# Sixteen landing places, two query tiles by channel and five weight places at the head of a two-layer trunk kernel

## The chip, the cores and the metric

One Trainium2 chip, all 8 cores. Each core runs the same program on its own stretch of tokens; the cores don't talk to each other. The time is the device time of the slowest core, in microseconds. Before the change it was 1019.15 us (median of 3 runs, 1017.01 to 1019.72).

## The reference

A trunk of two layers over x (1024 tokens, 1024 channels), with a conditioning vector c. All is float32.

```
c_act = silu(c)
for l in (0, 1):
    sh_m, sc_m, gt_m, sh_f, sc_f, gt_f = split(c_act @ ada_w[l] + ada_b[l], 6)
    h = rmsnorm(x, norm_g[l,0]) * (1 + sc_m) + sh_m
    y = retention(h) if l == 0 else swa_sink_attention(h, shared k and v)
    x = x + (1 + gt_m) * rmsnorm(y, norm_g[l,1])
    h = rmsnorm(x, norm_g[l,2]) * (1 + sc_f) + sh_f
    x = x + (1 + gt_f) * rmsnorm(conv_ffn(h), norm_g[l,3])
    if l == 0: shared k, v from adaln(x, kv_norm_g, kv_shift, kv_scale) @ kv_w
```

The retention layer projects h to queries, keys, values and a gate (4 heads; query and key width 256, value width 512), turns queries and keys by rotary tables, weights the scores by a decay, and multiplies the normed result by silu(gate). What the change touches is the start: silu(c), the first two modulation vectors (the scale sc_m and the shift sh_m of layer 0), the modulated norm of x, and the query and gate projections.

## The kernel before

Each core owns 130 tokens of the output and works on a window of 260 tokens (W, positions PRIOR = 764 to 1024 of its own copy of x, channels on the partitions, 8 channel tiles of 128). The 764 tokens ahead of the window only matter as keys and values of the retention layer.

**The stream.** All weights come as tiles of 128 x 1024 float32 (0.524 MB, "512.0 KB" in the profile) in one fixed order, STREAM. Two kinds matter here. A "unit" is a tile of a modulation matrix, transposed: VectorE multiplies it by silu(c), spread over all partitions (c_row), and sums along the row, which gives one column (128 channels) of a modulation vector (`units`, L1236). A weight tile serves 24 matmuls. The order is 16 units (8 for sc_m of layer 0, then 8 for sh_m), 8 query tiles (N_Q = 0 to 7), 16 gate tiles (N_G = 8 to 23), then the key tiles (N_K) with further units between. SyncE issues all stream transfers on its own queue (L412), and before each one waits until the earlier user of the same landing place is done. Up to the value stage there are three landing places (PLACES, the entry `(0, 3)`); later stages have five and seven, in memory that is free by then.

**Splitting weights.** Every weight tile is split in a rounded part (ScalarE, L882) and a remainder (VectorE, L1253); the split pair goes into one of NW = 3 places. A product is three matmuls (L422 to L424: high x high, high x low, low x high), so a tile of 8 channel tiles against 260 tokens is 24 matmuls. `feed(n)` does the splits up to tile n; ScalarE first waits until TensorE is done with the tile three before.

**The head.** ScalarE issues the transfers of c (spread to all partitions by the transfer), the x window, the tables, cols and pos, then runs silu(c) (L894) and the squares of the window (L896). TensorE sums the squares (L469), and a short chain through VectorE, GpSimd (the power -0.5, L1710) and TensorE spreads 1/rms over the partitions into bank 6. VectorE works through 6 + 1 + 9 units around it, forms `amul` = (1 + sc_m) g, and then per channel tile k: `token_tmp` (x times amul times 1/rms, L1309), ScalarE's `tokens_hi` (adds the shift and rounds, L913), `token_lo` (the remainder, L1315). TensorE's first query tile waits per k for that.

**Queries.** Tiles 0 to 7 in order, two per head; after each head VectorE turns it with qtab (L1326 to L1333, `rotate_q`). Between them TensorE sums the squares of the 768 key tokens in two halves (`key_squares`, L488, after tiles 3 and 5), each after ScalarE squared half of the keys' x (L919). The keys' x comes in two transfers, issued by ScalarE (`keys_in`, L906): the first within the loop over k, the second after the first head is rounded. qtab (L901) is issued after 15 units; ktab (L939), the mask table and the store of the position bias (bias_dram, L944) later in this stage.

**Gates.** Tiles 8 to 23 (f = 0 to 15): ScalarE applies silu (L952) and stores the result to DRAM (L954). From f = 3 on the 764 key tokens are modulated beside them, in `TOKEN_STEPS`: `token_tmp` and `token_lo` on VectorE, `tokens_hi` on ScalarE. The key stage follows; its first tile waits per channel tile for the key tokens.

The order on every engine is written out by hand. The listing below shows the functions that the diff touches.

## Time and profile before

| | |
|---|---|
| time of three runs | 1017.01, 1019.15, 1019.72 us |
| the profiled execution's own time | 1020.02 us |
| its span (core 1, the slowest) | 1018.2 us |
| spans of the eight cores | 1005.9 to 1018.2 us |
| mean granted TensorE clock by core | 0.932 to 0.939 |
| TensorE matmul busy | 909.4 us, 89% |
| VectorE, ScalarE, GpSimd busy | 705.1, 442.2, 171.8 us |
| moved by transfers | 192.88 MB, mean 189 GB/s |

The profile is of one execution on its slowest core. Matmuls are pipelined, so a busy TensorE isn't TensorE at its peak; a granted clock of 0.5 is 1.2 GHz, 1.0 is 2.4 GHz. An idle time in brackets at the end of a row is the time the engine sat before the instruction, and what ended it. Transfers of SyncE's queue stand as q1, those of ScalarE's queue as q10.

### The profile page before, as it was taken

To read this page: it belongs to the slowest core of one execution; us is meant where nothing else is said; L and a number is where in the kernel's file an instruction comes from. 1 tells how busy PE (TensorE), PEld (TensorE's weight loads), DVE (VectorE), ACT (ScalarE), POOL (GpSimd) and SP (SyncE) were. 2 spreads that over 40 slices of the span, in tenths; PEclk is the share of its full clock that TensorE was granted. 3 is DMA by queue.
4 is the path that set the end of the run, shared out by engine and by line. 5 is a ranking of instruction groups with operands and counts; after the bars stand their busy time and mean duration, and the time that the engine had idled before them with its cause. 6 is when DMAs were issued, how large, how long until landed. Compare 5 with 4: busy or idle time off the path is not lost.

```text
span 1018.2 us, 16496 instructions; the slowest of 8 cores (1005.9 to 1018.2 us)
## 1 busy us (share of the span) xinstructions
PE 909.4 (89%) x6616; PEld 837.0 (82%) x6616; DVE 705.1 (69%) x1092; ACT 442.2 (43%) x797; POOL 171.8 (17%) x144
## 2 busy tenths in 40 slices
PE   2189789999999989997999999999997879999896
PEld 1078788888899989987979999999786447999896
DVE  2665465877668778876667776788578625899853
ACT  1144352222313223323446666534355534898762
POOL 0000000000000001210245445411000000255422
PEclk9579899999999999889999999999998559999999
DMA  8886763333378799669916666699525004578670
GB/s 224 243 273 168 204 189 106 104 103 104 100 222 269 231 299 292 209 215 268 327 48 188 186 185 182 195 301 333 195 83 163 21 5 160 168 264 261 229 238 22
DMA packets 58915, 192.88 MB, mean 189 GB/s; under 512 B 6101, under 2 KB 13655, under 8 KB 58583
## 3 DMA queue, kind: packets, MB, share of 16 engines
q1 hardware_dynamic: 48384, 176.18, 54.1%
q10 hardware_dynamic: 10455, 15.65, 6.1%
q8 instruction: 52, 0.85, 0.3%
q14 instruction: 24, 0.20, 0.1%
HBM read 188.08 MB, written 3.73 MB: 188 GB/s over the span
## 4 chain that ended last, share of the span: by engine, by line
PE 45%; DVE 23%; DMA 17%; issue 6%; ACT 6%; POOL 2%; ACTq 1%; SPq 0%; DVEq 0%; POOLq 0%
DMA raw<-in_stream 17%; PE ps L422 11%; PE ps L423 10%; PE ps L424 10%; DVE w_split L1253 8%; DVE raw L1236 4%; ACT w_split L882 3%; PE ps L428 3%; PE ps L429 2%; PE ps L661 2%; PE ps L838 2%; PE ps L461 2%; PE ps L781 1%; POOL w_split L1720 1%; DVE conv L1599 1%
## 5 line engine op out<-in xcount | busy, mean ns | idle before, releaser
L1253 DVE TENSOR_TENSOR w_split<-raw,w_split 128x1024 fp32r<-128x1024 f32 x194 | 248.4, 1285 | 99.6 <-ACT w_split L882 98.9
L882 ACT ACTIVATE w_split<-raw 128x1024 fp32r<-128x1024 f32 x224 | 234.9, 1053 | 158.8 <-DMA raw<-in_stream 113.3
L1236 DVE SCALAR_TENSOR_TENSOR raw<-raw,c_row 128x1024 f32<-128x1024 f32 x112 | 153.5, 1380 | 41.6 <-DMA raw<-in_stream 41.1
L422 PE MATMUL ps<-tokens,w_split 128*128 128x260 f32 (+1 forms) x448 | 148.5, 331 | 33.3 <-DVE w_split L1253 28.6
L423 PE MATMUL ps<-tokens,w_split 128*128 128x260 f32 (+1 forms) x448 | 145.6, 325 | 0.0
L424 PE MATMUL ps<-tokens,w_split 128*128 128x260 f32 (+1 forms) x448 | 145.3, 324 | 0.0
L1720 POOL TENSOR_TENSOR w_split<-raw,w_split 128x1024 fp32r<-128x1024 f32 x30 | 72.5, 2418 | 425.5 <-ACT w_split L882 425.4
L422 PEld LDWEIGHTS ps<-tokens,w_split 128*128 128x128 f32 x448 | 89.0, 199 | 42.3 <-DVE w_split L1253 30.8
L422 PE MATMUL ps<-h_layer,w_split 128*128 128x260 f32 x384 | 109.8, 286 | 1.8 <-POOL h_layer L1739 0.9
L423 PE MATMUL ps<-h_layer,w_split 128*128 128x260 f32 x384 | 108.5, 283 | 0.0
L424 PE MATMUL ps<-h_layer,w_split 128*128 128x260 f32 x384 | 108.5, 283 | 0.0
L423 PEld LDWEIGHTS ps<-tokens,w_split 128*128 128x128 f32 x448 | 89.0, 199 | 5.8
L424 PEld LDWEIGHTS ps<-tokens,w_split 128*128 128x128 f32 x448 | 88.8, 198 | 5.6
L428 PE MATMUL ps<-h_layer,w_split 128*128 128x260 f32 x352 | 88.2, 292 | 0.9 <-DVE w_split L1253 0.9
L429 PE MATMUL ps<-h_layer,w_split 128*128 128x260 f32 x352 | 86.6, 283 | 0.0
L422 PE MATMUL ps<-scores,w_split 128*128 128x260 f32 (+1 forms) x256 | 72.8, 284 | 5.5 <-DVE w_split L1253 5.5
L422 PEld LDWEIGHTS ps<-h_layer,w_split 128*128 128x128 f32 x384 | 72.3, 188 | 3.7 <-issue 1.9
L424 PE MATMUL ps<-scores,w_split 128*128 128x260 f32 (+1 forms) x256 | 72.3, 282 | 0.0
L424 PEld LDWEIGHTS ps<-h_layer,w_split 128*128 128x128 f32 x384 | 72.3, 188 | 0.0
L423 PE MATMUL ps<-scores,w_split 128*128 128x260 f32 (+1 forms) x256 | 72.2, 282 | 0.0
L423 PEld LDWEIGHTS ps<-h_layer,w_split 128*128 128x128 f32 x384 | 72.2, 188 | 0.0
L428 PEld LDWEIGHTS ps<-h_layer,w_split 128*128 128x128 f32 x352 | 66.3, 188 | 2.0 <-DVE w_split L1253 1.4
(202 smaller groups left out, 2003.1 us busy)
## 6 DMA issues: line engine op xcount, KB each, us to landing
raw<-in_stream SPq DMA_DIRECT2D x328, 512.0 KB, 5.1
raw<-in_xt SPq DMA_DIRECT2D x8, 512.0 KB, 5.8
x_keys<-in_x ACTq DMA_DIRECT2D x2, 1528.0 KB, 10.5
gs_dram<-spare ACTq DMA_DIRECT2D x16, 130.0 KB, 2.7
silu_g<-gs_dram ACTq DMA_DIRECT2D x1, 2080.0 KB, 11.9
x_keys<-in_x ACTq DMA_DIRECT2D x1, 1040.0 KB, 17.1
qtab<-in_qtab ACTq DMA_DIRECT2D x1, 1040.0 KB, 8.9
bias_dram<-bias_row ACTq DMA_DIRECT2D x1, 1040.0 KB, 13.3
```

What stands on the lines that cost most here:

```text
L422: pe.matmul(o, wh, xh, start=first, stop=False)
L423: pe.matmul(o, wh, xl, start=False, stop=False)
L424: return pe.matmul(o, wl, xh, start=False, stop=last)
L428: pe.matmul(o, wh, x, start=first, stop=False)
L429: return pe.matmul(o, wl, x, start=False, stop=last)
L461: last = pe.matmul(to[0:QB, j:j + 1], squares[:, k, QB * j:QB * j + QB], mean_d[:, 0:1], start=(i == 0), stop=(i == len(tiles) - 1))
L661: pe.matmul(bank(5)[:, 0:3 * P], ident, tab[:, 0:3 * P], start=True, stop=True)
L838: last = pe.matmul(bank(4 + b)[HD * half:HD * half + HD, 0:W], vtok[0:rows, j, b, P * t + HD * half:P * t + HD * half + HD], pT[0:rows, g ...
L882: act.activation(w_r[:, m % NW, 0, :], landed(act, PLACE[m]), ACT.Copy).then_inc(w_hi, 1)
L1236: v.scalar_tensor_tensor(r, r, 1.0, c_row, ALU.mult, ALU.mult, accum_out=mods[:, u:u + 1]).then_inc(unit_used, 1)
L1253: v.tensor_tensor(w_r[:, m % NW, 1, :], landed(v, PLACE[m]), w_r[:, m % NW, 0, :].bitcast(F32), ALU.subtract).then_inc(raw_used, 1)
L1720: gp.tensor_tensor(w_r[:, m % NW, 1, :], landed(gp, PLACE[m]), w_r[:, m % NW, 0, :].bitcast(F32), ALU.subtract).then_inc(raw_used_pool, 1)
```

## The change

The first 16 units get landing places of their own, in the memory where the tokens (H) stand later, so SyncE issues them without a wait. The query and gate stages up to f = 11 have five weight places instead of three (place 3 and the new place 7 are the two halves of ktab's memory); from f = 12 on the three old ones. ktab is therefore loaded by ScalarE at f = 12. SyncE's queue now starts with the x window, and takes cols and pos after the fourth and the sixth unit. The stream order is 8 units, query tiles 0 and 1, 8 units, the other tiles.

c arrives on one partition only; ScalarE takes its silu there, TensorE spreads it over the partitions with two matmuls against a row of ones, and ScalarE copies it back. 1/rms is multiplied into x ahead of the shift (two VectorE operations of 4 x 260 columns). The shift's eight columns are then finished one by one: per channel tile k VectorE does one unit, adds its bias, ScalarE makes the modulated tile (Identity with scale and bias, then a rounding Copy), VectorE the remainder, and TensorE does the six matmuls of query tiles 0 and 1 with channel tile k. The remaining query tiles run as before. qtab is issued after k = 3, the first half of the keys' x after k = 5, and the small product of the position bias goes behind query tile 3 into bank 6.

```diff
-UNITS_BEFORE = {N_Q: 2 * KT, N_V: 11}
+FIRST = 2
+UNITS_BEFORE = {N_Q: KT, N_Q + FIRST: KT, N_V: 11}
...
-PLACES = [(PLACE[N_UP0], 7), (PLACE[N_XT + 2], 5), (0, 3)]
+KTAB_PLACES = (3, 7)
+UNIT_PLACES = 8
+N_KTAB = N_G + 12
+PLACES = [(PLACE[N_UP0], range(7)), (PLACE[N_XT + 2], range(5)), (PLACE[N_KTAB], range(3)), (0, (0, 1, 2, 3, 7))]
 def _places():
     last, count, made = {}, {}, []
     for i in range(len(STREAM)):
-        n = next(b for start, b in PLACES if i >= start)
-
-        r = min(range(n), key=lambda r: last[r] + 8 * (STREAM[last[r]][0] == "tokens") if r in last else -1)
+        if STREAM[i][0] == "unit" and STREAM[i][1] < 2 * KT:
+            made.append((UNIT_PLACES + STREAM[i][1], 0, None))
+            continue
+        those = next(b for start, b in PLACES if i >= start)
+
+        r = min(those, key=lambda r: last[r] + 8 * (STREAM[last[r]][0] == "tokens") if r in last else -1)
         made.append((r, count.get(r, 0), last.get(r)))
         count[r] = count.get(r, 0) + 1
         last[r] = i
@@ -127,6 +134,7 @@
 RAW = _places()
+KTAB_USERS = [max(i for i in range(PLACE[N_KTAB]) if RAW[i][0] == place) for place in KTAB_PLACES]
...
-            view("raw5", q_at, 2080, 1024), view("raw6", q_at, 3104, 1024)]
+            view("raw5", q_at, 2080, 1024), view("raw6", q_at, 3104, 1024),
+            view("raw7", ktab_at, 0, 1024)] + [
+            view(f"raw_first{u}", ha_at, 1024 * u, 1024) for u in range(2 * KT)]
...
+            sp.dma_start(x_k[:, :, PRIOR:S], x_d[:, :, PRIOR:S]).then_inc(x_in[0], 16)
             for i in range(len(STREAM)):
                 place, before, earlier = RAW[i]
                 if earlier is not None:
                     used(sp, earlier)
-                elif place in (3, 4):
+                if i >= PLACE[N_XT + 2] and place in (3, 4):
                     sp.wait_ge(k_lo, 2 * RH)
-                elif place >= 5:
+                elif place in (5, 6) and earlier is None:
                     sp.wait_ge(r_mul, RH)
                 sp.dma_start(raw_places[place], pieces[i]).then_inc(raw_in[place], 16)
+                if i == 3:
+                    sp.dma_start(cols, cols_d).then_inc(tabs_in, 16)
+                if i == 5:
+                    sp.dma_start(pos, pos_d).then_inc(tabs_in, 16)
...
-            pe.wait_ge(tabs_in, 48)
+            pe.wait_ge(ones_set, 2)
+            pe.wait_ge(c_silu, 1)
+            for half in range(2):
+                last = pe.matmul(bank(half), spare[0:1, 0:P], c_row[0:1, 512 * half:512 * half + 512], start=True, stop=True)
+            last.then_inc(c_spread, 1)
+
+            pe.wait_ge(tab_in, 16)
...
+            ws = [w_ready(N_Q + i) for i in range(FIRST)]
+            pe.wait_ge(c_ready, 1)
+            for k in range(KT):
+                pe.wait_ge(hw_lo, k + 1)
+                for i, (wh, wl) in enumerate(ws):
+                    last = three(bank(i)[:, 0:W], wh[:, k, :], wl[:, k, :], H[:, k, PRIOR:S],
+                                 H[:, k, S + PRIOR:2 * S], k == 0, k == KT - 1)
+                    if k == KT - 1:
+                        last.then_inc(w_done, 1)
+            for n in range(N_Q + FIRST, N_G):
                 h, t = (n - N_Q) // 2, (n - N_Q) % 2
                 wh, wl = w_ready(n)
                 if h >= 2:
                     pe.wait_ge(q_rot, h - 1)
-                if n == 2:
-                    pe.wait_ge(row_copied, 1)
                 for k in range(KT):
-                    if n == N_Q:
-                        pe.wait_ge(hk_lo, k + 1)
                     last = three(bank(2 * (h % 2) + t)[:, 0:W], wh[:, k, :], wl[:, k, :], H[:, k, PRIOR:S],
                                  H[:, k, S + PRIOR:2 * S], k == 0, k == KT - 1)
                 last.then_inc(w_done, 1)
+                if n == 3:
+                    pe.wait_ge(hot_in, 32)
+                    pe.matmul(bank(6)[0:QH, 0:ML], rel[0:33, 0:QH], hot[0:33, :], start=True, stop=True).then_inc(row_done, 1)
...
-            act.dma_start(c_row, c_d.to_broadcast([P, D])).then_inc(c_in, 16)
-            act.dma_start(x_k[:, :, PRIOR:S], x_d[:, :, PRIOR:S]).then_inc(x_in[0], 16)
-            act.dma_start(tab[:, 0:T_MASK], tab_d[:, 0:T_MASK]).then_inc(tabs_in, 16)
-            act.dma_start(cols, cols_d).then_inc(tabs_in, 16)
-            act.dma_start(pos, pos_d).then_inc(tabs_in, 16)
-            act.wait_ge(ones_set, 1)
+            act.dma_start(c_row[0:1, :], c_d).then_inc(c_in, 16)
+            act.dma_start(tab[:, 0:T_MASK], tab_d[:, 0:T_MASK]).then_inc(tab_in, 16)
+            act.wait_ge(c_in, 16)
+            act.activation(c_row[0:1, :], c_row[0:1, :], ACT.Silu).then_inc(c_silu, 1)
+            act.wait_ge(c_spread, 1)
+            act.activation(c_row, bank(0, 2), ACT.Copy).then_inc(c_ready, 1)
+            act.wait_ge(x_in[0], 16)
+            act.activation(sq_w, x_k[:, :, PRIOR:S], ACT.Square).then_inc(sq_done, 1)
...
+            def window_hi(k):
+
+                act.wait_ge(sh_set, k + 1)
+                act.wait_ge(xr_done, k + 1)
+                if k >= 4:
+                    act.wait_ge(hw_lo, k - 3)
+                act.activation(hw_tmp[:, k % 4, :], sq_w[:, k, :], ACT.Identity, scale=amul[:, k:k + 1],
+                               bias=mods[:, MOD["sh_m0"] + k:MOD["sh_m0"] + k + 1]).then_inc(hw_tmp_out, 1)
+                act.wait_ge(hw_tmp_out, k + 1)
+                act.activation(H[:, k, PRIOR:S], hw_tmp[:, k % 4, :], ACT.Copy).then_inc(hw_hi, 1)
...
+            feed(N_Q + FIRST - 1)
             for k in range(KT):
-                tokens_hi(k)
-                if k in (1, 4):
-                    feed(N_Q + k // 4)
+                window_hi(k)
+                if k == 3:
+                    act.dma_start(qtab, qtab_d).then_inc(qtab_in, 16)
                 if k == 5:
                     keys_in(0)
-            feed(N_Q + 2)
+            feed(N_Q + FIRST)
             query_hi(0)
             keys_in(1)
             key_squares(0)
+            act.wait_ge(row_done, 1)
+            act.activation(brow[0:QH, :], bank(6)[0:QH, 0:ML], ACT.Copy).then_inc(row_copied, 1)
             query_hi(1)
             key_squares(1)
-            act.dma_start(ktab, ktab_d).then_inc(ktab_in, 16)
...
+                if f == N_KTAB - N_G:
+                    for i in KTAB_USERS:
+                        used(act, i)
+                    act.dma_start(ktab, ktab_d).then_inc(ktab_in, 16)
...
-            units(6)
+            units(5)
...
-            units(9)
+            units(2)
+            v.wait_ge(tabs_in, 32)
+            used(v, STREAM.index(("unit", KT - 1)))
+            link(v.tensor_tensor(mods[:, 0:KT], mods[:, 0:KT], cols[:, C_ADAB:C_ADAB + KT], ALU.add))
             link(gain(amul, "sc_m0", norm_at(0, 0)))
             v.wait_ge(rs_spread, 1)
-
-            def token_place(i):
-                k = i % KT
-                if i < KT:
-                    return hw_tmp[:, k % 4, :], slice(PRIOR, S), bank(6)[:, 0:W]
-                return ring[:, k % 4, 0:PRIOR], slice(0, PRIOR), rs_k[:, 0:PRIOR]
-
-            def token_tmp(i):
-                tmp, tok, rs = token_place(i)
-                k = i % KT
-                v.scalar_tensor_tensor(tmp, x_k[:, k, tok], amul[:, k:k + 1], rs, ALU.mult, ALU.mult).then_inc(hk_tmp, 1)
-
-            def token_lo(i):
-                tmp, tok, _ = token_place(i)
-                k = i % KT
-                v.wait_ge(hk_hi, i + 1)
-                v.scalar_tensor_tensor(H[:, k, S + tok.start:S + tok.stop], tmp,
+            for half in range(2):
+                ks = slice(4 * half, 4 * half + 4)
+                v.tensor_tensor(sq_w[:, ks, :], x_k[:, ks, PRIOR:S], bank(6)[:, 0:W].unsqueeze(1).to_broadcast([P, 4, W]),
+                                ALU.mult).then_inc(xr_done, 4)
...
+            def window_lo(k):
+                v.wait_ge(hw_hi, k + 1)
+                v.tensor_tensor(H[:, k, S + PRIOR:2 * S], hw_tmp[:, k % 4, :], H[:, k, PRIOR:S].bitcast(F32),
+                                ALU.subtract).then_inc(hw_lo, 1)
+
+            for k in range(KT + 1):
+                if k < KT:
+                    u = KT + k
+                    units(1)
+                    used(v, STREAM.index(("unit", u)))
+                    v.tensor_tensor(mods[:, u:u + 1], mods[:, u:u + 1], cols[:, C_ADAB + u:C_ADAB + u + 1],
+                                    ALU.add).then_inc(sh_set, 1)
+                if k == 0:
+                    feed(N_Q + FIRST - 1)
+                if k > 0:
+                    window_lo(k - 1)
...
-            for i in range(KT + 1):
-                if i < KT:
-                    token_tmp(i)
-                if i > 0:
-                    token_lo(i - 1)
-                if i in (2, 5):
-                    feed(N_Q + i // 5)
-            feed(N_Q + 2)
+            feed(N_Q + FIRST + 1)
```

## Rows read from the trace of the kernel before

**Rows 1.** The page: the chain that ended last, shares of the span by line

```profile
DMA raw<-in_stream 17%; PE ps L422 11%; PE ps L423 10%; PE ps L424 10%; DVE w_split L1253 8%; DVE raw L1236 4%; ACT w_split L882 3%; PE ps L428 3%; PE ps L429 2%; PE ps L661 2%; PE ps L838 2%; PE ps L461 2%; PE ps L781 1%; POOL w_split L1720 1%; DVE conv L1599 1%
```

**Rows 2.** Windows: stretch, us, busy PE, PEld, DVE, ACT, POOL, clock, DMA share, GB/s

```profile
40.00:50.00 10.00, 0.00 (x0) 0.00 (x0) 6.96 (x15) 1.67 (x3) 0.00 (x0) 0.50 0.78 220
...
110.00:120.00 10.00, 6.72 (x40) 6.72 (x41) 5.53 (x5) 4.93 (x7) 0.00 (x0) 0.66 0.69 234
```

**Rows 3.** Transfers in 0 to 50 us: the total, then queue, packets, MB, share

```profile
DMA packets 4230, 11.56 MB, mean 231 GB/s; under 512 B 411, under 2 KB 1724, under 8 KB 4208
...
q1 hardware_dynamic: 2500, 9.13, 62.7%
q10 hardware_dynamic: 1730, 2.43, 19.4%
```

**Rows 4.** Waits of SyncE's queue, 0 to 200 us: total, times, longest

```profile
SPq L412 <- DVE raw L1236: 50.8, 20, 13.5
```

**Rows 5.** Timeline of the head: start us, us, engine, line, operation, idle before

```profile
44.89 1.23 DVE L1236 SCALAR_TENSOR_TENSOR raw<-raw,c_row 128x1024 f32<-128x1024 f32 x1 [2.12 <-DMA raw<-in_stream]
...
50.22 1.23 DVE L1253 TENSOR_TENSOR w_split<-raw,w_split 128x1024 fp32r<-128x1024 f32 x1
...
52.55 0.48 DVE L1315 SCALAR_TENSOR_TENSOR tokens<-spare,mods,tokens 128x260 fp32r<-128x260 f32 x1
52.67 0.51 ACT L913 ACTIVATE tokens<-spare,mods 128x260 fp32r<-128x260 f32 x1 [0.28 <-DVE spare L1309]
...
54.55 1.06 ACT L882 ACTIVATE w_split<-raw 128x1024 fp32r<-128x1024 f32 x1 [1.36 <-DMA raw<-in_stream]
54.56 0.40 ACTq L906 DMA_DIRECT2D x_keys<-in_x  x1
```

**Rows 6.** Timeline of TensorE's matmuls, two pairs in a row

```profile
61.72 0.42 PE L424 MATMUL ps<-tokens,w_split 128*128 128x260 f32 x1
61.94 0.42 PE L422 MATMUL ps<-tokens,w_split 128*128 128x260 f32 x1
...
63.91 0.28 PE L423 MATMUL ps<-tokens,w_split 128*128 128x260 f32 x1
64.03 0.28 PE L424 MATMUL ps<-tokens,w_split 128*128 128x260 f32 x1
```

**Rows 7.** Timeline of the query stage: first and last rotation, the first squares

```profile
64.42 0.43 DVE L1326 TENSOR_TENSOR turned<-ps,qtab 128x260 f32<-128x260 f32 x1 [3.61 <-PE ps L424]
...
67.39 2.76 ACT L919 ACTIVATE key_squares<-x_keys 128x3072 f32<-128x3072 f32 x1
...
70.73 4.68 PE L488 MATMUL ps<-key_squares,tab 128*128 128x384 f32 x14
...
92.75 0.43 DVE L1326 TENSOR_TENSOR turned<-ps,qtab 128x260 f32<-128x260 f32 x1 [4.74 <-PE ps L424]
```

**Rows 8.** Transfers of 50 to 60 us by queue, and landing of x_keys' transfers

```profile
q10 hardware_dynamic: 365, 1.62, 59.8%
q1 hardware_dynamic: 380, 1.36, 35.0%
...
DMA to landing us min/median/max: 10.1/11.0/17.1
```

**Rows 9.** Gate stage: timeline of ScalarE, TensorE's wait in 100 to 130 us, chain

```profile
94.90 0.66 ACTq L944 DMA_DIRECT2D bias_dram<-bias_row  x1
...
110.86 1.06 ACT L882 ACTIVATE w_split<-raw 128x1024 fp32r<-128x1024 f32 x1 [9.29 <-DMA raw<-in_stream]
...
PE ps L422 <- DVE w_split L1253: 5.3, 1, 5.3
...
96.03 14.75 DMA raw<-in_stream
```

**Rows 10.** Transfers of 90 to 115 us: count, KB each, median us to landing

```profile
raw<-in_stream SPq DMA_DIRECT2D x5, 512.0 KB, 11.3
bias_dram<-bias_row ACTq DMA_DIRECT2D x1, 1040.0 KB, 13.3
```

More of the change, by code:

```diff
@@ L312, in trunk @@
         rsk_done, zero_set = sem("rsk_done"), sem("zero_set")
+        c_silu, c_spread, xr_done = sem("c_silu"), sem("c_spread"), sem("xr_done")
+        sh_set, hw_tmp_out, hw_hi, hw_lo, tab_in = (sem(n) for n in ("sh_set", "hw_tmp_out", "hw_hi", "hw_lo", "tab_in"))
         lo_out, u_sum, y_sum = sem("lo_out"), sem("u_sum"), sem("y_sum")
@@ L470, in _ @@
             last.then_inc(st_used, 1)
-            pe.wait_ge(hot_in, 32)
-            pe.wait_ge(ones_set, 1)
-            pe.matmul(bank(2)[0:QH, 0:ML], rel[0:33, 0:QH], hot[0:33, :], start=True, stop=True).then_inc(row_done, 1)
             pe.wait_ge(ms_row_out, 1)
@@ L490, in key_squares @@
                 last.then_inc(st_used, 1)
-            for n in range(N_Q, N_G):
+            ws = [w_ready(N_Q + i) for i in range(FIRST)]
[8 more added lines that the diff above has]
+            for n in range(N_Q + FIRST, N_G):
                 h, t = (n - N_Q) // 2, (n - N_Q) % 2
@@ L515, in _ @@
                     pe.wait_ge(g_silu, f - 3)
+                elif f == 2:
+                    pe.wait_ge(row_copied, 1)
                 elif f == 0:
@@ L542, in key_block @@
                         if h == 0 and b == 0 and t == 0:
-                            pe.wait_ge(hk_lo, KT + k + 1)
+                            pe.wait_ge(hk_lo, k + 1)
                         last = three(bank(2 * b + t), wh[:, k, :], wl[:, k, :], H[:, k, tok],
@@ L906, in keys_in, with tokens_hi @@
                 act.dma_start(x_k[:, ks, 0:PRIOR], x_d[:, ks, 0:PRIOR]).then_inc(x_in[1 + half], 16)
-            def tokens_hi(i):
-                part, k = i // KT, i % KT
-                act.wait_ge(hk_tmp, i + 1)
-                src, tok = (hw_tmp[:, k % 4, :], slice(PRIOR, S)) if part == 0 else (ring[:, k % 4, 0:PRIOR], slice(0, PRIOR))
-                act.activation(H[:, k, tok], src, ACT.Identity,
+            def window_hi(k):
[7 more added lines that the diff above has]
+                act.activation(H[:, k, PRIOR:S], hw_tmp[:, k % 4, :], ACT.Copy).then_inc(hw_hi, 1)
+            def tokens_hi(k):
+                act.wait_ge(hk_tmp, k + 1)
+                act.activation(H[:, k, 0:PRIOR], ring[:, k % 4, 0:PRIOR], ACT.Identity,
                                bias=mods[:, MOD["sh_m0"] + k:MOD["sh_m0"] + k + 1]).then_inc(hk_hi, 1)
@@ L1238, in units @@
                     united[0] += 1
-                    if u % KT == KT - 1:
+                    if u % KT == KT - 1 and u > 2 * KT:
                         used(v, i)
@@ L1286, in gain @@
                 return v.scalar_tensor_tensor(dst, mods[:, m:m + KT], 1.0, cols[:, g_at:g_at + KT], ALU.add, ALU.mult)
+            v.memset(spare[0:1, 0:P], 1.0).then_inc(ones_set, 1)
             v.memset(rel[0:64, :], 1.0).then_inc(ones_set, 1)
+            v.memset(zeros.bitcast(F32), 0.0).then_inc(zero_set, 1)
             v.wait_ge(c_ready, 1)
-            v.memset(zeros.bitcast(F32), 0.0).then_inc(zero_set, 1)
-            units(6)
+            units(5)
             v.wait_ge(st_used, 1)
@@ L1316, in token_lo, with token_tmp @@
+            def token_tmp(k):
+                v.scalar_tensor_tensor(ring[:, k % 4, 0:PRIOR], x_k[:, k, 0:PRIOR], amul[:, k:k + 1], rs_k[:, 0:PRIOR],
+                                       ALU.mult, ALU.mult).then_inc(hk_tmp, 1)
+            def token_lo(k):
+                v.wait_ge(hk_hi, k + 1)
+                v.scalar_tensor_tensor(H[:, k, S:S + PRIOR], ring[:, k % 4, 0:PRIOR],
                                        mods[:, MOD["sh_m0"] + k:MOD["sh_m0"] + k + 1],
-                                       H[:, k, tok].bitcast(F32), ALU.add, ALU.subtract).then_inc(hk_lo, 1)
+                                       H[:, k, 0:PRIOR].bitcast(F32), ALU.add, ALU.subtract).then_inc(hk_lo, 1)
@@ L1366, in _ @@
                 for step, k in TOKEN_STEPS[f]:
-                    (token_tmp if step == "scale" else token_lo)(KT + k)
+                    (token_tmp if step == "scale" else token_lo)(k)
             def rotate_k(i, h, b):
```

11 lines of the change are left out of this document (2 added, 9 removed).

## The prediction, made before the changed kernel was run

> **What bounds the kernel now.** The chain that ended last comes first, because it says what a saved microsecond is worth. The largest single line on it is not an engine but the wait for stream tiles, 17% of the span [rows 1]; the rest is mostly the three matmul lines. So I asked where in time that wait lies. The windows show it at the head: from 40 to 50 us TensorE does nothing at all, at 1.2 GHz, while the DMA engines are busy for 0.78 [rows 2]. That figure is a warning: the transfers of the first 50 us are not idle, they moved 11.56 MB [rows 3]. SyncE's queue did wait 50.8 us for VectorE's units [rows 4], yet other transfers filled part of these gaps. Hence the landing places can't take those 50.8 us out; what can be won is the unused share (1 - 0.627 - 0.194 = 0.18 of 50 us, 9 us at most) and what stands behind the last unit. That is the timeline's part: the last unit starts at 44.89, but the second query tile's weights reach ScalarE at 54.55, the first head can only be turned at 64.42 [rows 5, 7]. Between 44.89 and 64.42 lie 19.5 us for work that is 48 matmuls of 0.12 to 0.22 us [rows 6]. The second loss of the kind is in the gate stage, at 110.86 [rows 9].
>
> **Part 1: until the last shift unit.** Bytes that must land ahead of it: the x window 1.065 MB, the head of tab 0.197, cols 0.274, pos 0.150, together 1.69 MB in short rows, and 18 tiles (16 units, query tiles 0 and 1) of 0.524 MB. The spread c (0.524 MB) falls away. Speed at full share, from [rows 3]: SyncE's queue 9.13 MB / (0.627 x 50 us) = 291 GB/s, 1.80 us a tile; ScalarE's, with the short rows, 2.43 / (0.194 x 50) = 250 GB/s. So 1.69 MB takes 6.7 us, 18 tiles 32.4 us, and with 3 us for the first issue and the last landing (estimate) unit 15 is there at 42.1. Bounds: 11.13 MB at the mean rate of these 50 us, 231 GB/s, is 48.2 us; at the speeds of 50 to 60 us, 1.36 MB / (0.35 x 10) = 389 and 271 GB/s [rows 8], it is 33.5 us.
>
> **Part 2: the loop by channel.** VectorE does per k one unit of 1.23 us, the bias of one column (0.15, estimate), and a remainder like L1315's, 0.48 [rows 5]: 1.86 us, about the 1.80 of a tile. So the loop can be bound by VectorE. Unit 8 lands at 3 + 6.7 + 11 x 1.8 = 29.5; the unit, its bias and the two weight remainders of `feed` (2 x 1.23 [rows 5]) end at 33.3; seven rounds of 1.86 end at 46.3. By then unit 15 has long landed (42.1, or 43.6 with qtab's transfer beside it). Behind the last shift: ScalarE's two passes 2 x 0.51 and a hand-over, VectorE 0.48 [rows 5], six matmuls at 0.22 [rows 6], since I take the clock as low there: 48.8 for both query tiles. Bounds: with unit 15 at 48.2, 48.2 + 1.4 + 1.1 + 0.5 + 1.3 = 52.5; with the fast rates unit 8 is there at 24.0, and the same loop ends at 43.3. I take 48.8, as [rows 3] is the same stretch with the same mix. Against 64.42 that is 15.6 us (11.9 to 21.1).
> What this part adds elsewhere costs nothing as long as the sc_m units are paced by transfers: silu on one partition, the two spreading matmuls and the copy come ahead of the first units, where VectorE waits for tiles, and the two products of x with 1/rms fall between unit 7 and unit 8, where two weight tiles (3.6 us) pass. If that cover is gone they cost at most their own 2 x 1.2 us (estimate by a 1024-column pass, 1.23 [rows 5]).
>
> **Part 3: the query stage behind it.** Tile 2 can start at 49.4: its rounding waits behind ScalarE's last window pass (47.0), then 1.06 and 1.23 [rows 5]. A tile is 24 x 0.12 = 2.9 us at 2.4 GHz and 24 x 0.22 = 5.3 at 1.2 [rows 6]. I take 4.6 for tile 2 and 2.9 for tile 3, so TensorE reaches the first key squares at 57.2, the small bias product of about 0.3 us included. What is late next is the keys' x. ScalarE issues it after window step 5, at 42.9, behind qtab (issued at 39.2) on the same queue, and beside it SyncE now has five tiles on the way instead of at most three. Left on ScalarE's queue at 42.4 are 0.80 MB of qtab and 1.57 of keys; from 50 to 60 us that queue moved 1.62 MB in 10 us against SyncE's [rows 8]: 14.6 us, so 57.0, with landing 58.0. The squares take 2.76 [rows 7]: 60.8. TensorE waits 3.6 us. Then squares 14 matmuls in 4.68, so 16 in 5.3 [rows 7]: 66.1; tiles 4 and 5: 71.9; second squares (its transfer, issued at 54.5, is over well before 70) 77.2; tiles 6 and 7: 83.0. Before, that point is 92.75 [rows 7]: the gain is 9.7, as 3.6 us of waiting and a slow tile 2 eat part of the 15.6. Before, the keys' x was issued at 54.56 [rows 5], 9.9 us ahead of the first rotation; now it is 5.9 us ahead of the same point. The squares were ready at 67.39 + 2.76 = 70.15 and used at 70.73 [rows 7], so nothing was to spare there. Bounds: with keys in time the stage ends at 79.4, gain 13.3. With ScalarE's queue always last, behind 7 tiles, keys land 7 us later, gain 2.7.
> In sentences that the sum can do without: [rows 8] give ScalarE's queue 1.62 of 2.98 MB while both are full. The Trainium skill, "DMA: Bandwidth & Descriptors", section on queues, rings and completion order, says that each DMA engine takes the queues in turns, packet by packet; this speaks against the deeper SyncE queue, which now always has work to take turns with. The rows agree roughly; with exact halves of 299 GB/s the keys would land 1.3 us later and the gain be 8.4.
>
> **Part 4: the gate stage.** At 94.90 ScalarE stores the position bias, which needs 13.3 us [rows 9, 10]; the tile issued at 96.03 lands 14.75 us later, at 110.86 its rounding starts after 9.29 us, and TensorE waits 5.3 us [rows 9]. The clock falls with it: 0.66 as the mean of 110 to 120 [rows 2] means about 6.8 us at 1.2 GHz, 3.5 of them with TensorE running (from 113.3), a loss of 1.8. With five places the transfers run two tiles further ahead, 5.8 us of TensorE, and the two tiles next in line are issued before the store. Gain 5.3 + 1.8 = 7.1. Bounds: 0, if the store delays those tiles too; 9.0, if the token steps behind also lose their queueing. I take 7.1, since 5.8 of cover against a 5.3 wait is just enough.
>
> **Part 5: edits at nothing.** ktab (1.05 MB) moves from the query stage to f = 12. Its users are long done, so ScalarE doesn't wait; the key stage needs it at least four gate tiles later, 12 us [rows 6], and its own 3.6 us at 291 GB/s [rows 3] go beside the prefetch of three tiles, 8.7 us of TensorE. Without that cover it would cost these 3.6 us. Three places from f = 12 on are what was there. The units behind are the same in number and order, so from the key stage on the kernel is shifted, not changed.
>
> **Sum.** 9.7 + 7.1 = 16.8 us. The profiled execution took 1020.02 us with a span of 1018.2; its own time becomes 1003.2. It lies 0.9 above the median of the runs, 1019.15, so the prediction is 1002.3.
>
> **Rivals.**
> Keys in time: the queues run as fast as in [rows 8] from the start and the squares wait for nothing. For it: 291 GB/s is a mean over a stretch with gaps. Against: eight cores draw at once. Gain 13.3 + 7.1 + 2 from a faster loop: 996.7. Chance 0.18.
> Supply is the bound: the head's transfers keep the mean rate of 231 GB/s, the keys' x lands at the late bound, and the store still stalls half of what it did. For it: share 0.78 to 0.82 was already used. Also in here: that SyncE can't put that many transfers out at once, so the landing places don't do what they say. Gain 2.7 + 3.5 to 2.7 + 7.1: about 1010. Chance 0.24.
> Slower: TensorE stays at 1.2 GHz through the query stage. The loop by channel gives it 1.3 us of matmuls in 1.86, and a wait of 3.6 us follows. Price: tiles 2 to 7 at 5.3 instead of 2.9 (14.4, less 1.7 already counted), the squares 10.6 more, less 2.4 inside the wait: 21, so 1023. It decides from a loss of 16.8, seven tiles' worth. For it: after the pause before 113.3 the clock was low [rows 2]. Against: it was back within 3.5 us of running there, and [rows 6] show the same at 62 to 64. Chance 0.04. The Trainium skill, "TensorE: Matmul & The Clock Gate", section on HAM oscillation, says that bursts of matmuls with waits for data between them can start each time at half rate; the rows show one such fall in this kernel, not a repeated one.
> No change (0.02): both gains are given back later to a transfer wait that I don't see.
>
> **How the numbers follow.** Forecast 0.52, with a range of its own of 999 to 1007. About 0.3% (3 us) is what this kernel's measurement can tell from no change. The range 996 to 1010 reaches to both neighbours and leaves out about 0.2. Faster 0.94, same 0.02, slower 0.04.
>
> **What would show it.** No DMA wait of VectorE beyond unit 8's; both first tiles done at about 49; TensorE waiting 2 to 5 us for the key squares; the last rotation of queries at 83; no wait of TensorE at the bias store; key stage begun 17 us earlier. It is wrong if unit 15 starts later than 48, or if the gate stage still shows a stall over 3 us.

## The result, and the profile after

The changed kernel took 1013.53 us (median of 7 runs, lowest 1008.63) against 1018.64 us for the kernel before in the same series; the ratio is 0.9941 with a 95% interval of 0.9918 to 0.9964. Measured again beside the last experiments it was 0.9926 (0.9904 to 0.9948). So it is faster, by some 6 us, not by the 16.8 of the forecast, and 1013.5 lies above the range of 996 to 1010. In some executions of any of these kernels the cores of one die run slower than the others; such executions (the 1064.94 here) and such cores (4 to 7 in g2's row below) are left out.

The profiled execution has core 7 as its slowest (1013.0 us); the rows of the kernel before are those of core 1, its slowest. Its head, read as a timeline:

```profile
11.13 1.94 ACT L922 ACTIVATE squares_window<-x_keys 128x2080 f32<-128x2080 f32 x1 [2.13 <-DMA x_keys<-in_x]
13.16 1.23 DVE L1275 SCALAR_TENSOR_TENSOR raw_first<-raw_first,c_row 128x1024 f32<-128x1024 f32 x1 [12.01 <-DMA raw_first<-in_stream]
...
28.87 2.38 DVE L1344 TENSOR_TENSOR squares_window<-x_keys,ps 128x1040 f32<-128x1040 f32 x2
31.17 1.22 DVE L1275 SCALAR_TENSOR_TENSOR raw_first<-raw_first,c_row 128x1024 f32<-128x1024 f32 x1
...
40.24 0.37 ACTq L964 DMA_DIRECT2D qtab<-in_qtab  x1
43.17 1.22 DVE L1275 SCALAR_TENSOR_TENSOR raw_first<-raw_first,c_row 128x1024 f32<-128x1024 f32 x1
43.59 0.40 ACTq L929 DMA_DIRECT2D x_keys<-in_x  x1
44.85 1.22 DVE L1275 SCALAR_TENSOR_TENSOR raw_first<-raw_first,c_row 128x1024 f32<-128x1024 f32 x1
47.39 0.43 DVE L1349 TENSOR_TENSOR tokens<-spare,tokens 128x260 fp32r<-128x260 f32 x1 [0.79 <-ACT tokens L940]
49.62 0.39 PE L439 MATMUL ps<-tokens,w_split 128*128 128x260 f32 x1 [0.77 <-DVE w_split L1292]
50.77 0.42 DVE L1381 TENSOR_TENSOR turned<-ps,qtab 128x260 f32<-128x260 f32 x1
```

From unit 8 at 31.17 on no unit has a DMA wait in its brackets: the loop by channel is VectorE's own, 1.68 us a round (43.17 to 44.85). The query tiles 0 and 1 are done 0.77 ahead of 49.62, near 48.8, and the first rotation starts at 50.77 where it was 64.42 [rows 7]. The head did what it should. What comes behind it:

```profile
52.91 0.38 ACTq L929 DMA_DIRECT2D x_keys<-in_x  x1
...
61.25 2.76 ACT L952 ACTIVATE key_squares<-x_keys 128x3072 f32<-128x3072 f32 x1 [7.62 <-DMA x_keys<-in_x]
64.06 8.39 PE L508 MATMUL ps<-key_squares,tab 128*128 128x384 f32 x16 [7.89 <-ACT key_squares L952]
...
78.05 5.32 PE L508 MATMUL ps<-key_squares,tab 128*128 128x384 f32 x16
...
89.17 0.43 DVE L1381 TENSOR_TENSOR turned<-ps,qtab 128x260 f32<-128x260 f32 x1 [4.74 <-PE ps L441]
91.32 0.70 ACTq L979 DMA_DIRECT2D bias_dram<-bias_row  x1
```

The keys' x, issued at 43.59, lets the squares start only at 61.25; TensorE waits 7.89 us, and then needs 8.39 us for 16 matmuls (each of these f32 matmuls of the code stands as two in the profile) that take 5.32 the second time. The granted clock says why; windows of the same kernel (stretch, length, busy time of PE, PEld, DVE, ACT and POOL, clock, DMA share, GB/s):

```profile
40.00:50.00 10.00, 7.42 (x39) 6.08 (x40) 8.50 (x19) 7.15 (x13) 0.00 (x0) 0.86 1.00 319
50.00:60.00 10.00, 6.17 (x50) 5.54 (x48) 6.80 (x16) 1.28 (x3) 0.00 (x0) 0.99 0.99 299
...
64.00:72.50 8.50, 8.44 (x18) 4.74 (x19) 3.04 (x4) 2.79 (x6) 0.00 (x0) 0.64 0.44 148
```

The first row answers to the empty one in [rows 2]. The last one has a clock of 0.64: behind the wait TensorE worked for much of the first squares at 1.2 GHz. The last rotation starts at 89.17, against 92.75 [rows 7]. In the gate stage TensorE's waits for weights between 90 and 115 us, one row of 5.3 in [rows 9], are now short:

```profile
PE ps L439 <- DVE w_split L1292: 1.2, 2, 0.9
```

Single cores differ by some us, so kernels are compared below by means over all eight cores of the profiled execution: the starts of the first and last query rotation, the time from the first to the last silu of the gates, and the first rotation of the keys. All are read from the same rows in each core's trace. The ratio is that of the times, each to the kernel before in the same series.

| kernel | first rot. | last rot. | silu, first to last | keys' first rot. | ratio to before (95%) |
|---|---|---|---|---|---|
| before | 62.7 | 91.5 | 58.7 | 164.7 | 1 |
| the changed kernel | 52.2 | 89.1 | 53.5 | 157.0 | 0.9941 (0.9918 to 0.9964) |
| again (a_again) | 51.0 | 89.7 | 53.8 | 157.9 | 0.9926 (0.9904 to 0.9948) |
| e1 keys' x on SyncE | 55.2 | 84.4 | 54.5 | 153.4 | 0.9877 (0.9825 to 0.993) |
| e2 wait filled | 52.2 | 87.4 | 53.8 | 155.7 | 0.9925 (0.9897 to 0.9953) |
| e3 three places | 51.5 | 79.6 | 59.0 | 153.1 | 0.9899 (0.9847 to 0.9952) |
| e4 squares later | 52.2 | 83.1 | 53.5 | 151.1 | 0.9852 (0.9821 to 0.9883) |
| f1 five from tile 8 | 51.6 | 84.1 | 54.3 | 152.8 | 0.9895 (0.986 to 0.9931) |
| f2 three, qtab early | 52.8 | 80.7 | 59.1 | 154.2 | one run, 1009.97 us |
| f3 before, five places | 62.7 | 93.3 | 53.5 | 161.2 | 1.0004 (0.9981 to 1.0027) |
| f4 f1, squares later | 52.1 | 80.7 | 53.3 | 148.5 | 0.9833 (0.9802 to 0.9866) |
| g1 five from tile 10 | 51.4 | 80.2 | 53.9 | 148.5 | 0.984 (0.9823 to 0.9857) |
| g2 g1, squares later (cores 0 to 3) | 51.9 | 80.3 | 53.5 | 148.2 | 0.9839 (0.9808 to 0.9871) |

The mean over the cores of the keys' first rotation comes 7.7 us earlier in the changed kernel, and the mean span falls from 1011.4 to 1004.0, by 7.4: what is won at the head arrives at the end. The 9 us that are missing were lost before the key stage.

### The profile page after: what moved, and what is told of

The parts are those of the page before. It is cut to its first block, busy times and chain, and to the rows that moved or that the text cites. A ratio compares the mean times of both kernels' runs of the same rounds, so it can differ in the third digit from the quotient of the medians.

```text
span 1013.0 us, 16611 instructions; the slowest of 8 cores (996.6 to 1013.0 us)
## 1 busy us (share of the span) xinstructions
PE 921.1 (91%) x6620; PEld 842.3 (83%) x6620; DVE 700.0 (69%) x1094; ACT 448.5 (44%) x806; POOL 174.3 (17%) x144
## 4 chain that ended last, share of the span: by engine, by line
PE 49%; DVE 23%; DMA 14%; issue 6%; ACT 6%; POOL 2%; SPq 1%; ACTq 0%; DVEq 0%; POOLq 0%
PE ps L439 12%; PE ps L440 11%; PE ps L441 11%; DMA raw<-in_stream 11%; DVE w_split L1292 8%; DVE raw L1275 3%; ACT w_split L912 3%; PE ps L445 3%; PE ps L446 2%; PE ps L478 2%; PE ps L691 2%; DMA x_keys<-in_x 2%; PE ps L868 2%; DMA raw_first<-in_stream 1%; PE ps L508 1%
## 5 line engine op out<-in xcount | busy, mean ns | idle before, releaser
L1275 DVE SCALAR_TENSOR_TENSOR raw<-raw,c_row 128x1024 f32<-128x1024 f32 x96 | 131.0, 1372 | 32.1 <-DMA raw<-in_stream 31.8
L1768 POOL TENSOR_TENSOR w_split<-raw,w_split 128x1024 fp32r<-128x1024 f32 x30 | 75.0, 2500 | 419.5 <-ACT w_split L912 419.4
L439 PEld LDWEIGHTS ps<-tokens,w_split 128*128 128x128 f32 x448 | 87.6, 195 | 29.1 <-issue 10.1
L440 PEld LDWEIGHTS ps<-tokens,w_split 128*128 128x128 f32 x448 | 87.6, 195 | 5.8
L441 PEld LDWEIGHTS ps<-tokens,w_split 128*128 128x128 f32 x448 | 87.4, 195 | 5.6
```

The source lines that it names most:

```text
L439: pe.matmul(o, wh, xh, start=first, stop=False)
L440: pe.matmul(o, wh, xl, start=False, stop=False)
L441: return pe.matmul(o, wl, xh, start=False, stop=last)
L1275: v.scalar_tensor_tensor(r, r, 1.0, c_row, ALU.mult, ALU.mult, accum_out=mods[:, u:u + 1]).then_inc(unit_used, 1)
L1768: gp.tensor_tensor(w_r[:, m % NW, 1, :], landed(gp, PLACE[m]), w_r[:, m % NW, 0, :].bitcast(F32), ALU.subtract).then_inc(raw_used_pool, 1)
```

## The experiments

**The theory**: the keys' x lands late, because two more tiles of SyncE go out ahead of it, and the wait costs twice, by itself and by the clock behind it. **The rivals**: transfers are the bound whatever their order; the squares are slow because of traffic beside them; or the gain is swallowed in the gate stage.

### e1: the first half of the keys' x on SyncE's queue

```
+                if i == PLACE[N_Q + FIRST] - 1:
+                    sp.dma_start(x_k[:, 0:4, 0:PRIOR], x_d[:, 0:4, 0:PRIOR]).then_inc(x_in[1], 16)
...
-                if k == 5:
-                    keys_in(0)
```

> The first half of the keys' x goes out on SyncE's queue right behind the 16th unit, ahead of query tiles 2 to 6, instead of on ScalarE's queue behind qtab; nothing else changes. Theory (the query stage is held by the landing of that transfer): it lands near 46 instead of 61, TensorE's wait of 7.9 us before the first key squares shrinks under 1 us, the clock doesn't fall, the last query rotation starts at 78 to 81 on core 7 instead of 89.2, and the time falls by 8 to 11 us against the changed kernel. Rival (transfers are the bound of the stage, and bytes put first here are missing there): the query weights or qtab come late instead, TensorE waits as long at tiles 2 to 4, last rotation within 2 us of 89, time unchanged.

The last rotation came at 86.1 on core 7 and at 84.4 in the mean, 4.7 us earlier than in the changed kernel, about half of the forecast gain. Core 7, ScalarE's and TensorE's timeline:

```profile
53.47 1.06 ACT L914 ACTIVATE w_split<-raw 128x1024 fp32r<-128x1024 f32 x1 [5.16 <-DMA raw<-in_stream]
...
55.84 0.59 PE L441 MATMUL ps<-tokens,w_split 128*128 128x260 f32 x1 [6.02 <-DVE w_split L1292]
...
63.94 5.43 PE L510 MATMUL ps<-key_squares,tab 128*128 128x384 f32 x16
```

The squares now follow tile 3 without a wait and run in 5.43 us, but query tile 2 waits for its weights, 5.16 us on ScalarE and 6.02 on TensorE, and it starts at the low clock (0.50 in 55 to 57 us). On the other cores that wait is 4.6 to 6.2 us. Both sides got half: the keys' landing did hold the stage, and the same bytes put in front are missing behind. The time (0.9877) is some 6 us below the changed kernel's instead of 8 to 11, with intervals that overlap.

### e2: the wait filled with matmuls that are not used

```
+                if n == 3:
+                    for _ in range(11):
+                        pe.matmul(bank(5)[:, 0:3 * P], ident, tab[:, 0:3 * P], start=True, stop=True)
                 if n in (3, 5):
```

> Eleven matmuls of the identity with the tables (384 columns, into a bank that the squares overwrite) stand between query tile 3 and the first key squares, so TensorE runs through most of its wait; they compute nothing that is used. Theory (half of the loss is the clock that falls in the wait): the squares' 16 matmuls take about 5.3 us instead of 8.4, the last rotation comes 2.5 to 3.5 us earlier than 89.2 though the keys land no earlier. Rival (the squares are slow because transfers fill the memory beside them): still 8 us or more, last rotation at 89 or later.

Core 7, TensorE's timeline:

```profile
55.94 7.36 PE L536 MATMUL ps<-tab 128*128 128x384 f32 x22
64.12 5.43 PE L508 MATMUL ps<-key_squares,tab 128*128 128x384 f32 x16 [0.81 <-ACT key_squares L955]
```

and its window of 65 to 75 us, where the changed kernel has 0.75:

```profile
65.00:75.00 10.00, 10.00 (x62) 8.14 (x61) 3.04 (x4) 5.68 (x6) 0.00 (x0) 1.00 0.38 118
```

The squares start when they did (64.12, 64.06) and take 5.43 instead of 8.39: the clock, not the traffic. On core 7 the last rotation is at 86.3, 2.9 earlier; in the mean 1.7. Core 7 had lost the most: over the eight cores the first squares took 7.5 us in the mean (6.9 to 8.4) in the changed kernel and 5.4 here, and they start 0.4 us later. In the whole time (0.9925) it can't be told from the changed kernel.

### e3: three weight places, the rest of the change as it is

```
-..., (PLACE[N_KTAB], range(3)), (0, (0, 1, 2, 3, 7))]
+..., (PLACE[N_KTAB], range(3)), (0, range(3))]
```

> The changed kernel with the old three weight places in query and gate stages (ktab still loaded at f = 12). Theory (five places are what removes the stall at the bias store): from the first to the last silu of the gate stage 57 to 59 us, as before the change, instead of 53.2 to 56, a tile landing near 14 us beside the store and a wait of TensorE near 5 us; time 3 to 6 us above the changed kernel. A shallower SyncE queue should let the keys' x land 1 to 3 us earlier, so part is given back. Rival (the store's stall went because the store comes at another moment than before): first to last silu stays at 53 to 56.

Core 7, TensorE's and ScalarE's timeline, and TensorE's wait in 80 to 115 us:

```profile
55.95 5.43 PE L508 MATMUL ps<-key_squares,tab 128*128 128x384 f32 x16 [0.17 <-ACT key_squares L952]
66.97 5.32 PE L508 MATMUL ps<-key_squares,tab 128*128 128x384 f32 x16
...
94.99 1.06 ACT L912 ACTIVATE w_split<-raw 128x1024 fp32r<-128x1024 f32 x1 [8.06 <-DMA raw<-in_stream]
...
PE ps L439 <- DVE w_split L1292: 4.8, 2, 4.1
```

The gate stage did what was expected: 59.0 us in the mean, and the stall beside the store is back (8.06 on ScalarE, 4.1 on TensorE). What I had put at 1 to 3 us was the surprise. The last rotation is at 79.6 in the mean, 9.5 us earlier than with five places, so that this kernel, with less of the change, is not slower than the changed one (0.9899) but if anything faster. The two extra places cost 9.5 us in the query stage and win 5.5 in the gate stage.

Why, is in the transfers. Core 7, queue, packets, MB and share of the 16 engines, first the changed kernel in 40.5 to 43.5, then in 43.5 to 49.5 us:

```profile
q1 hardware_dynamic: 278, 1.01, 102.7%
...
q10 hardware_dynamic: 237, 1.35, 71.2%
q1 hardware_dynamic: 154, 0.54, 29.3%
```

and with three places in the same two stretches:

```profile
q1 hardware_dynamic: 166, 0.59, 51.4%
q10 hardware_dynamic: 38, 0.32, 38.3%
...
q10 hardware_dynamic: 458, 1.82, 95.4%
q1 hardware_dynamic: 26, 0.09, 4.6%
```

In both, qtab is issued at 40 (40.24 and 39.84) and SyncE issues nothing between 36 and 49 us, as its places are full. With five places ScalarE's queue moves no byte before 43.5, and 1.35 MB by 49.5; with three it has moved 2.14 MB by then. The pause from qtab's issue to its first bytes was 1.4 to 1.8 us there (issued at 39.84, first bytes between 41.2 and 41.6), against more than 3.2 here. From 49.6 on SyncE issues again, and what is left of the keys' x has to share. The two tiles in front cost twice.

### e4: the key squares behind query tiles 5 and 6

```
-                if n in (3, 5):
-                    key_squares(n // 2 - 1)
+                if n in (5, 6):
+                    key_squares(n - 5)
```
ScalarE's squares move with them: half 0 behind `query_hi(1)`, half 1 behind `query_hi(2)`.

> The key squares stand behind query tiles 5 and 6 instead of 3 and 5, with ScalarE's squares moved to match; transfers as in the changed kernel. Theory (TensorE waits because of the place of the squares in its order): tiles 4 and 5 fill the wait, at most 3 us of it is left, the clock stays up, last rotation at 80 to 83 on core 7 instead of 89.2, time 5 to 8 us lower. Rival (what is won here is swallowed by the gate stage's transfers): last rotation at 80 to 83, but first to last silu grows by as much and the time stays.

Core 7, TensorE's timeline:

```profile
63.89 5.43 PE L508 MATMUL ps<-key_squares,tab 128*128 128x384 f32 x16 [0.52 <-ACT key_squares L952]
73.20 5.43 PE L508 MATMUL ps<-key_squares,tab 128*128 128x384 f32 x16 [1.00 <-ACT key_squares L952]
```

The first squares start at the same time as in the changed kernel (64.06), but two query tiles are done by then, and the wait is 0.52. Last rotation 81.6 on core 7 and 83.1 in the mean, ratio 0.9852, silu unchanged at 53.5: the gate stage swallows nothing. The transfers are asked for in the same order, so these 6 us come back by the order of the work on TensorE and ScalarE alone. The waits aren't gone on every core: on core 0 TensorE still waits 3.83 us for the first squares.

### f1: three places for the queries, five from the first gate tile

```
-..., (PLACE[N_KTAB], range(3)), (0, (0, 1, 2, 3, 7))]
+..., (PLACE[N_KTAB], range(3)), (PLACE[N_G], (0, 1, 2, 3, 7)), (0, range(3))]
```

> The changed kernel with three weight places for the query tiles and five only from the first gate tile to f = 11. Theory (two tiles more ahead of qtab and the keys' x cost the query stage some 9 us, two tiles more ahead of the bias store win the gate stage some 5 us, and the two are separate): mean over the cores of the last rotation at 79 to 81, as with three places (79.6; 89.1 in the changed kernel), first to last silu 53 to 55 as with five (53.5), time 997 to 1004, below both. Rival (five places need the query stage to fill, the tiles are fetched too late for the store): silu stays at 57 to 59 and the time at that of three places, about 1008.

Half of it held. Silu is at 54.3, but the last rotation at 84.1, not 80. Core 7:

```profile
58.55 7.12 PE L509 MATMUL ps<-key_squares,tab 128*128 128x384 f32 x16 [1.70 <-ACT key_squares L953]
71.95 5.43 PE L509 MATMUL ps<-key_squares,tab 128*128 128x384 f32 x16 [0.52 <-ACT key_squares L953]
```

Core 7 is not typical here. On the other seven cores the first squares take 5.43 us, and in the mean of all eight they start at 57.6, as with three places (57.4). What comes late is the second half of the keys' x. Core 5, ScalarE's row for it, and core 0, TensorE's row:

```profile
70.43 2.76 ACT L953 ACTIVATE key_squares<-x_keys 128x3072 f32<-128x3072 f32 x1 [9.55 <-DMA x_keys<-in_x]
...
72.50 7.12 PE L509 MATMUL ps<-key_squares,tab 128*128 128x384 f32 x16 [2.45 <-ACT key_squares L953]
```

TensorE waits 0.5 to 5.2 us for the second squares, and on four cores they are slow as well. In the mean they start 14.2 us behind the first, against 11.1 in e3. Neither of my two theories expected this. SyncE now issues three tiles at 54.7 on core 7, two more than with three places at that point, beside the keys' second half. That the two extra tiles 8 and 9 are the cause is what g1 tests.

### f2: three places, qtab issued earlier

```
-                if k == 3:
+                if k == 0:
                     act.dma_start(qtab, qtab_d).then_inc(qtab_in, 16)
```

> Three places throughout (as in e3), and ScalarE issues qtab after window step 0, near 33.5, instead of after step 3, near 40. Theory (a transfer of ScalarE's queue starts only when what SyncE has handed out before is through): its landing takes longer by what it is issued earlier, from 7 to 8 us to 11 or more, hardly any of its bytes move before 39, and the last shift units land as before. Rival (the queues take turns from the start): qtab's bytes move within 2 us of its issue, it lands near 41, and the last units land about 3 us later.

Core 7: ScalarE's issue, the queues in 32 to 37 and in 37 to 40 us, and qtab's issue with its time to landing:

```profile
33.26 0.37 ACTq L964 DMA_DIRECT2D qtab<-in_qtab  x1
...
q1 hardware_dynamic: 475, 1.73, 102.6%
...
q10 hardware_dynamic: 74, 0.62, 58.1%
q1 hardware_dynamic: 104, 0.37, 42.2%
...
qtab<-in_qtab ACTq DMA_DIRECT2D x1, 1040.0 KB, 10.5
```

Issued 6.6 us earlier than in e3, its bytes begin only after 37, and it takes 10.5 us to land instead of 7.8. The strict form of the theory (hardly anything before 39) is wrong, since 0.62 MB moved from 37 to 40; so is the rival's 2 us. What stands: here a transfer of ScalarE's queue had to wait over 3 us while SyncE's queue used the whole of the engines, and then, until 40, had more than half of them. The last rotation (80.7) was no earlier.

### f3: the kernel before with five places alone

```
-PLACES = [(PLACE[N_UP0], 7), (PLACE[N_XT + 2], 5), (0, 3)]
+PLACES = [(PLACE[N_UP0], range(7)), (PLACE[N_XT + 2], range(5)), (PLACE[N_KTAB], range(3)), (0, (0, 1, 2, 3, 7))]
```

> The kernel before with one part of the change alone: five weight places up to f = 11 and ktab loaded at f = 12, units in these places too. Theory: the gate stage gains its 5 us (first to last silu 53 to 55, against a mean of 58.7), the query stage loses, because the keys' x stands behind more of SyncE's tiles: from first to last rotation 30 to 38 us instead of 28.8. In sum within 5 us of the kernel before. Rival (more places only help): the rotations stay at 28 to 29 us apart, and the time falls by 6 us or more.

First to last silu 53.5, as expected; from first to last rotation 30.6 instead of 28.8 us, and the time unchanged: 1.0004. The first rotation is where it was (62.7), so more places alone don't help the head either. The loss is smaller here than in the changed kernel, 1.8 us, and the keys' first rotation does come 3.5 us earlier; that this isn't seen in the time is left open: the interval reaches from 0.9981 to 1.0027, so up to 2 us may be hidden in it.

### f4: f1 with the squares later

> f1 with the key squares behind query tiles 5 and 6, as in e4. Theory: with three places the keys' x is there in time, so moving the squares wins nothing: last rotation within 1.5 us of f1's, time within 3 us of f1's. Rival (the squares' place matters by itself): 3 us or more faster than f1.

The edit is e4's on top of f1's. Last rotation 80.7 against 84.1, ratio 0.9833 against 0.9895. The theory as written fell, and the rival's number came true (some 6 us); but the theory's premise had fallen too, as in f1 the second half of the keys' x was not in time. Which of the two it was is settled by g2.

### g1 and g2: five places from tile 10, then also the squares later

```
-... (PLACE[N_G], (0, 1, 2, 3, 7)), (0, range(3))]
+... (PLACE[N_G + 2], (0, 1, 2, 3, 7)), (0, range(3))]
```

> Three places up to stream tile 9, five from tile 10 to f = 11 (f1 had them from tile 8, and its second key squares came 14.3 us behind the first instead of 11). Theory: tiles 8 and 9 no longer go out ahead of the second half of the keys' x, but tiles 10 and 11 are still there before the bias store. Mean last rotation 79 to 81 (f1: 84.1), first to last silu 53 to 55, time 998 to 1003. Rival (the store finds the two tiles not yet landed): silu 57 to 59, time as with three places, 1008.

All of it held but the time, 1003.99 us (before, in the same series: 1020.31), 1 us above its range. The mean last rotation is at 80.2, silu at 53.9. Its slowest core, 3, TensorE's timeline and waits from 48 to 115 us:

```profile
58.93 5.43 PE L509 MATMUL ps<-key_squares,tab 128*128 128x384 f32 x16
71.07 5.43 PE L509 MATMUL ps<-key_squares,tab 128*128 128x384 f32 x16 [0.91 <-ACT key_squares L953]
...
PE ps L440 <- DVE w_split L1293: 1.4, 2, 0.8
```

No long wait is left on this core in either stage (of 5.3 us at the store before [rows 9], 0.8 is left). In the mean the second squares start 11.6 us behind the first (f1: 14.2), while core 7 keeps its slow first squares (1.83 us of waiting, 7.1 us long), which are thus no effect of tiles 8 and 9. So the 3.9 us that f1 loses in the mean were tiles 8 and 9 beside the keys' x.

> g1 with the key squares behind query tiles 5 and 6. Theory: both halves of the keys' x are there in time in g1 already, so last rotation and time stay within 1.5 and 3 us of g1's. Rival (the squares' own place frees TensorE from its hand-overs with ScalarE): 3 us or more faster than g1.

g2 is at 0.9839 as g1 is at 0.984: with the keys in time the place of the squares is worth nothing that these intervals can tell. The control of that series, the changed kernel once more:

> The changed kernel again, on the chip of these runs: a time 4 to 8 us below the kernel before, mean last rotation at 88 to 90, first to last silu 53 to 55. If it lies elsewhere, the other comparisons with it are to be read with that spread.

It gave 0.9926, last rotation 89.7, silu 53.8. So g1, three places for the queries and two more only where the store needs them, beats both kernels: 16 us less than before, some 9 less than the changed kernel in the same series (mean times 1003.8 and 1012.6). f4 reaches the same (0.9833) with intervals that overlap.

## Why the prediction was wrong

**Part 1, until the last unit.** Forecast 42.1 for unit 15. VectorE never waited for it, and the transfers were faster than I took them. In the changed kernel's first 50 us (queue, packets, MB, share of the engines):

```profile
DMA packets 5130, 15.18 MB, mean 304 GB/s; under 512 B 504, under 2 KB 1817, under 8 KB 5001
...
q1 hardware_dynamic: 4616, 13.47, 81.5%
```

That is 13.47 / (0.815 x 50) = 330 GB/s for SyncE's queue, where [rows 3] had given 291.

**Part 2, the loop.** Forecast 48.8, came 48.8, though not by the terms. The round is 1.68 us, not 1.86, but unit 8 starts at 31.17, not 29.5: the two products of x with 1/rms (2.38 us from 28.87) stand on VectorE's path, since units 6 and 7 were only run after the chain of 1/rms, when the tiles for units 8 and 9 were no longer awaited. I had said what they cost if the cover is gone, and it was gone. Two misses of 1 to 2 us cancelled. In the mean over cores the first rotation comes 10.5 us earlier (62.7 to 52.2).

**Part 3, the query stage: the step that failed.** "Left on ScalarE's queue at 42.4 are 0.80 MB of qtab and 1.57 of keys" assumed that qtab had moved since 39.2. On core 7 it was issued at 40.24 and no byte of that queue moved before 43.5. I then let ScalarE's queue have 1.62 MB in 10 us from the start. So the squares could start at 61.25 instead of 58.0: 3.3 us. The second term is the clock, which I took as full behind a wait of 3.6 us: the wait became 7.9, and the squares 8.39 instead of 5.3: 3.1 us. Together 6.4 of the 6.2 us between my 83.0 and the measured 89.17 on that core. The gain of the stage was 2.4 us in the mean instead of 9.7. In the mean over the cores the wait is 7.3 us and the squares 7.5, so the clock's part is 2.2 us there. Tile 2 was faster than forecast, 49.62 for the start and tile 3 done by 55.6: the clock was already high in the loop by channel. It had begun the loop low and was full from its fourth round on:

```profile
36.00:42.00 6.00, 5.29 (x19) 4.47 (x20) 5.86 (x17) 3.78 (x8) 0.00 (x0) 0.50 1.02 344
43.00:49.00 6.00, 4.04 (x25) 3.10 (x24) 4.63 (x11) 4.45 (x8) 0.00 (x0) 1.00 1.01 322
```

The larger error is in the choice of what to weigh. I had the deeper queue as a reason for a wait of 3.6 us, and never asked what three places would give here, although part 4 needs five only at the store. e3 puts the cost of the two places at 9.5 us; my bound for part 3 (gain 2.7 to 13.3) did hold it, but the range that I gave did not: I put the late end together with a slow head, and gave it too small a weight.
From 40.5 to 43.5 us ScalarE's queue had been given the 1.07 MB of qtab and moved none of it, while SyncE's had all of the engines: the sharing began only some 3 us after the issue. Once both had new transfers, they shared evenly (core 7, 52 to 61.3 us: queue, packets, MB, share):

```profile
q10 hardware_dynamic: 453, 1.34, 49.9%
q1 hardware_dynamic: 400, 1.48, 48.1%
```

The rule that I set beside this part, the Trainium skill's "DMA: Bandwidth & Descriptors", section on queues, rings and completion order, has the queues take turns packet by packet. It agrees roughly with this stretch and not with the one from 40.5 to 43.5 us, where the measurement decides. What holds the bytes back there isn't shown.

**Part 4, the gate stage.** Forecast 7.1, came 5.2 in the mean (58.7 to 53.5). e3 and f3 show that it is the five places that do it. The longest wait for weights went from 5.1 to 1.0 us in the mean over cores, 4.1 where the forecast had 5.3 [rows 9]; the 1.1 us that are left of the 5.2 stand against 1.8 forecast for the clock, which wasn't measured by itself.

**Part 5.** ktab at f = 12 showed no wait of its own in what I read; the key stage starts as much earlier as the gates end.

**The rivals.** The one I named "supply is the bound", about 1010 with 0.24, was nearest in its mechanism (the keys' x near its late bound) and also in its number, but for a head that was not slow and a store that hardly stalled. Its own gains reached down to 2.7 + 3.5 = 6.2 us, close to the 6 that were measured; the range that I gave stopped at 1010 and left that end out. The rival on the other side, TensorE at 1.2 GHz, is in the result as one part in seven of its price: 3.1 of 21 us on core 7. The clock in 64 to 72.5 us was 0.64, and with the wait filled (e2) it was 1.00 in 65 to 75 us and the same 16 matmuls took 5.43 us. The Trainium skill's "TensorE: Matmul & The Clock Gate", section on HAM oscillation, has bursts of matmuls with waits for data between them start at half rate; this trace agrees at that one place.
The forecast sum of 16.8 us was measured as 7.6 at the key stage: 2.4 + 5.2.

## What to carry to other kernels

In this kernel more landing places weren't free prefetch: each one put a transfer in front of what the other queue issued next, and the user of that transfer paid (9.5 us for two places). Give places by stage, where a stall is seen, and ask of each what stands behind it. Where a wait can't be avoided, put other work of the same engine into it; here the wait of some 7 us cost its length and then, by a slower clock, 2 us more on the work behind.

## What the runs showed of the hardware

A transfer on ScalarE's queue moved nothing for more than 3 us after its issue while SyncE's queue held earlier ones (40.24 to 43.5 us in the changed kernel, 33.26 to 37 in f2; with three places, e3, it was 1.4 to 1.8 us), then had more than half of the engines (71.2% in 43.5 to 49.5, 58.1% in 37 to 40). One core took 15.18 MB in its first 50 us, 304 GB/s, where the kernel before had 231 with the engines at 0.82. TensorE began the loop by channel at 1.2 GHz (0.50 in 36 to 42 us, hardly a pause) and then kept the full clock (1.00 in 43 to 49) through rounds of six matmuls with pauses of up to 0.7 us; after the wait of 7.9 us it did not. After shorter waits both were seen: in f1 the squares took 7.12 us behind a wait of 1.70 (core 7), and 5.4 with the clock at 1.00 behind one of 3.13 (core 4).
